# Sample tokens' columns laid out side by side and turned over the full array

## The chip, the cores and the metric

One core of one Trainium2 chip runs the whole step. The metric is the device time of one execution in microseconds. An inference step is timed with its weights read from memory.

## What is computed

A decoder trunk of two layers over 256 prompt tokens and 32 sample tokens (8 sequences of 4 new tokens). Each layer reads four token mixers from one projection, gates and sums them, and adds a feed-forward part. Cut to what the change touches:

```python
def gla_recurrence(q, k, v, log_a, s0):        # A, in chunks of 64 tokens (4 for samples)
    bcum = cumsum(log_a); q_in = q * exp(bcum)
    att = where(causal, q_in @ (k * exp(-bcum)).T, 0)
    o = att @ v + q_in @ s
    s_new = exp(b_last) * s + (k * exp(b_last - bcum)).T @ v
def gmlp_spatial(v, w_s, b_s):                 # B, 128-position chunks, 4 channel groups
    s = tril(w_s[g]) @ v[g] + b_s
def trunk_layer(x, ...):
    z = rmsnorm(x) @ w_in + b_in               # a_q, a_k, a_v, ..., b_v, ..., d_q, d_k, d_v
    o_b = gelu(b_u) * gmlp_spatial(layernorm(gelu(b_v)), ...)
    x = x + (sum_b sigmoid(xn @ w_gate_b) * (o_b @ w_branch_b)) @ w_out
    x = x + swiglu(rmsnorm(x))
```

Everything is float32; results are kept at float32 accuracy.

## The kernel before, in words

Features lie on the 128 partitions and the 288 tokens (256 prompt, then 32 sample) on the columns. `z` holds 34 tiles of 128 features x 288 tokens (`A_K`, `A_V` the keys and values of the linear attention, `B_V` the gMLP values, `D_K` the attention keys), `gate` 32 more. Weights stream in blocks of 128 x 1024 through a ring of four slots: SP loads `raw`, ScalarE rounds it to `w_hi` (L916), GpSimd (`lo_part`, L1771) or VectorE (L1282) subtracts to `w_lo`, and TensorE runs three products per 128 x 128 unit (L442, L443, L447), 24 a block, some 3.2 us. ScalarE drains a block's bank (L921, L927) and then rounds the block three further on. In the first 70 blocks of a layer (34 of `z`, 32 of gates, 4 of branches) nearly all subtractions are GpSimd's.

The mixers are cut into steps and slipped between blocks. `STEP` is an order written out by hand: a step runs on TensorE and ScalarE once the block counter (`place`) has reached its number; VectorE works in a fixed order of its own, in which `CONV_RUNS` says how many pairs of convolution taps (L1365) come before each mixer step. Engines meet only through semaphores.

The steps that matter, each once a layer:

- Value turn (`v_turn`): the sample part of the four value tiles, 128 features x 32 tokens each, has to lie with tokens on the partitions, four copies one under another. `four_rows` makes each copy by a product with the identity into one group of 32 output partitions (L457): 16 products. Eight turns of the prompt's halves follow (L602), then the block's successor.
- ScalarE before it: `tok_copied` (L987 to L992, the last of them the q copies `q_smp`), then the exponentials of the first softmax (L1006).
- Key operation: VectorE multiplies the keys by `e_last` in place (L1498), 2 x 288 columns, behind L1492 and L1495.
- Key turn (`k_turn`): four turns of the prompt's keys (L627), `four_rows` for the two sample key tiles (8 products, L457), and four products that put the values of one head each into one group (L632). Waits for `k_last_done`, the key operation.
- Behind the key operation on VectorE: eight convolution taps (L1365), a memset (L1500), the masking of the attention (L1507, L1512), which `chunks` on TensorE waits for (`att_done`; L640, L652), then `k_own` (L1515), `q_own` (L1518, L1520), more taps and the state copy (L1530), on which `chunk1` waits (L661).
- gMLP: ScalarE scales (L1117), TensorE turns eight prompt halves (L743) and makes four products in groups for the samples (L745) and four for the corner of the spatial weights (L750, 4 columns each). VectorE spreads the corner to a block diagonal (L1591).

Of the kernel before, what the change touches and what calls it, by code (L numbers as in the profile page):

```python
# [27 lines left out]
P = 128  # L28
# [59 lines left out]
for _name, _n in (("eps6", 1), ("eps5", 1), ("heads", TS), ("of_head", P), ("ident", P), ("upper", P), ("band", 2 * P),  # L88
                  ("new", 2 * (P + TS)), ("seg", T), ("cos", T), ("sin", T),
                  ("gla", 64), ("gla_s", TS), ("of_b", 4 * DEC_B), ("of_4", 2), ("rep", TS), ("spread", P)):  # L90
    CONST_AT[_name] = _cols
    _cols += _n
# [47 lines left out]
def trunk_program(nc, dram):  # L140
# [3 lines left out]
    with ctx:  # L144
# [57 lines left out]
        def c(name, n=None, i=0):  # L202
# [22 lines left out]
            .rearrange("p (a n) -> p a n", a=2)  # L225
        v_tok_s = work[:, 2304:2816]
        k_tok = work[:, 2816:3328].rearrange("p (a n) -> p a n", a=2)
        k_tok_s = work[:, 3328:3584]
# [4 lines left out]
        old_out = work[:, 2048:2304]  # L233
        gla_o = z[:, A_Q:A_Q + 4, :]
        c_sq = z[:, C_G:C_G + 4, :]
        g_sq = work[:, 0:4 * T].rearrange("p (c t) -> p c t", t=T)
# [96 lines left out]
        def _(sp):  # L333
# [44 lines left out]
            for l in range(DEPTH):  # L378
# [18 lines left out]

                sp.wait_ge(E("gv_done"), 4 * (l + 1))
                sp.dma_start(row("gmlp_v", l).rearrange("p (c t) -> p c t", c=4), z[:, B_V:B_V + 4, SEQ:T]).then_inc(stored, 16)
# [35 lines left out]
        def _(pe):  # L435
# [13 lines left out]
            def split_mm(out, slot, u, rh, rl, start, stop):  # L449

                hi_mm(out, slot, u, rh, rl, start)
                return lo_mm(out, slot, u, rh, stop)

            def four_rows(bank, i, src):

                for j in range(4):
                    mm = pe.matmul(ps[TS * j:TS * j + TS, bank, i * P:(i + 1) * P], src, c("ident"), start=True, stop=True)  # L457
                return mm

# [9 lines left out]
            def mixers(l, l1):  # L469
# [44 lines left out]
                for half in range(2):  # L514
                    if half:
                        yield from at("smp_scores")
                        pe.wait_ge(kv_in, l1 * 32)
                        pe.wait_ge(E("q_smp"), l1)
                        for b in range(DEC_B):
                            g = slice(TS * (b % 4), TS * (b % 4) + TS)  # L520
                            col = (b // 4) * (P + TS)
                            pe.matmul(ps[g, 6, col:col + P], q_smp[:, b, :], k_hist[:, b * P:(b + 1) * P], start=True, stop=True)
                        for b in range(DEC_B):
                            g = slice(TS * (b % 4), TS * (b % 4) + TS)
                            col = (b // 4) * (P + TS) + P
                            mm = pe.matmul(ps[g, 6, col:col + TS], q_smp[:, b, :], z[:, D_K, SEQ:T], start=True, stop=True)
                        mm.then_inc(E("smp_scores"), 1)
                        yield from at("scores1")
                        pe.wait_ge(E("prob0_in"), l1)
# [65 lines left out]
                for t in (A_R - 2, A_R - 1):  # L595
                    wait_drained(pe, l, TZ + t)
                for h in range(4):
                    four_rows(6, h, z[:, A_V + h, SEQ:T])
                pe.wait_ge(E("prompt_od"), l1)
# [29 lines left out]
                for k in range(2):  # L629
                    four_rows(3, k, z[:, A_K + k, SEQ:T])  # L630
                for h in range(4):
                    mm = pe.matmul(ps[TS * h:TS * h + TS, 3, 2 * P:3 * P], z[:, A_V + h, SEQ:T], c("ident"), start=True, stop=True)  # L632
                mm.then_inc(E("k_turned"), 1)
                yield from at("chunks")
# [105 lines left out]
                for g in range(4):  # L740
                    pe.wait_ge(E("gv_done"), 4 * l + g + 1)
                    for a in range(2):
                        pe.transpose(ps[:, 4 + a, g * P:(g + 1) * P], z[:, B_V + g, a * P:(a + 1) * P], c("ident"))  # L743
                for g in range(4):
                    mm = pe.matmul(ps[TS * g:TS * g + TS, 6, 0:P], z[:, B_V + g, SEQ:T], c("ident"), start=True, stop=True)  # L745
                mm.then_inc(E("gv_turned"), 1)

                pe.wait_ge(E("w_sp_masked"), l1)
                for g in range(4):
                    mm = pe.matmul(ps[TS * g:TS * g + TS, 7, 0:DEC_T], c("rep", TS)[0:P], w_sp[:, g, 0:DEC_T],  # L750
                                   start=True, stop=True)
                mm.then_inc(E("corner"), 1)
                yield from at("mixed")
# [145 lines left out]
        def _(act):  # L899
# [60 lines left out]
            def mixers(l, l1):  # L960
# [29 lines left out]
                for kvh in range(2):  # L990
                    r = slice(64 * kvh, 64 * kvh + 64)
                    ins = act.activation(q_smp[r, :, 16 * kvh:16 * kvh + 16].rearrange("p b (j t) -> p b j t", j=4),  # L992
                                         z[r, D_Q:D_Q + 4, SEQ:T].rearrange("p j (b t) -> p b j t", b=DEC_B), ACT.Copy)
                ins.then_inc(E("q_smp"), 1)
                for blk, src, sums in ((0, prob0, "exp0"), (1, prob1, "exp1")):
                    if blk:
# [118 lines left out]
                for k in range(4):  # L1115
                    act.wait_ge(E("gm_scaled"), 4 * l + k + 1)
                    act.activation(z[:, B_V + k, :], z[:, B_V + k, :], ACT.Identity, scale=p("gmlp_g", k),  # L1117
                                   bias=p("gmlp_b", k)).then_inc(E("gv_done"), 1)
                yield from at("gv_copied")
                act.wait_ge(E("gv_turned"), l1)  # L1120
# [145 lines left out]
        def _(dve):  # L1266
# [150 lines left out]
            def mixers(l, l1, conv_steps):  # L1417
# [79 lines left out]
                dve.wait_ge(E("k_neg_done"), l1)  # L1497
                dve.tensor_tensor(z[:, A_K:A_K + 2, :], z[:, A_K:A_K + 2, :], e_last, ALU.mult).then_inc(E("k_last_done"), 1)  # L1498
                yield
# [3 lines left out]
                for par in range(2):  # L1503
                    for odd in range(2):
                        r = slice(64 * odd, 64 * odd + 64)
                        for hp in range(2):
                            dve.tensor_tensor(attz[r, 2 * hp + par, :, 64 * odd:64 * odd + 64],  # L1507
                                              ps[r, 4 + par, hp * P:(hp + 1) * P].rearrange("p (a i) -> p a i", a=2),
                                              c("gla", 64)[r].unsqueeze(1).to_broadcast([64, 2, 64]), ALU.mult)
                    for h in (par, 2 + par):  # L1510
# [66 lines left out]
            def gmlp(l, l1):  # L1577
# [12 lines left out]
                dve.wait_ge(E("corner"), l1)  # L1590
                dve.tensor_tensor(w_bd[:, :].rearrange("p (g t) -> p g t", t=DEC_T),  # L1591
                                  ps[:, 7, 0:DEC_T].unsqueeze(1).to_broadcast([P, 4 * DEC_B, DEC_T]),
                                  c("of_b", 4 * DEC_B).unsqueeze(2).to_broadcast([P, 4 * DEC_B, DEC_T]), ALU.mult)\
                    .then_inc(E("w_bd_done"), 1)
# [213 lines left out]
def constants():  # L1808
# [33 lines left out]
    put("sin", sin)  # L1842
    put("gla", (i[:, None] % 64) <= np.arange(64)[None, :])
    put("gla_s", np.tile((s[:, None] // DEC_T == s[None, :] // DEC_T) & (s[:, None] <= s[None, :]), (4, 1)))
# [4 lines left out]
    put("spread", np.broadcast_to(i[:, None] % TS == 0, (P, P)))  # L1849
    put("rep", np.arange(P)[:, None] == s[None, :] % DEC_T)  # L1850
    return t
# [96 lines left out]
```

## Time and profile before

| | |
|---|---|
| median of 3 runs | 1085.18 us (1085.07 to 1085.5) |
| span of the profiled execution | 1083.3 us |
| TensorE (PE) busy | 1077.8 us, 99% |
| VectorE (DVE) busy | 704.7 us, 65% |
| ScalarE (ACT) busy | 592.6 us, 55% |
| GpSimd (POOL) busy | 452.5 us, 42% |
| granted TensorE clock | 1.000, that is 2.4 GHz |
| memory traffic | 168 GB/s over the span |
| chain that ended last | 98% TensorE, 1% DMA |

How to read it: the profile is one execution; PE are matmul records and PEld the weight loads that run beside them. Records of pipelined matmuls overlap, so the distance of their starts tells what one costs and the length of a record doesn't. A float32 product shows as two records, a turn as one, and the products of the blocks (on rounded parts) as one each. The idle time in brackets at the end of a row is that of the engine just before the group, with who ended it. A record of VectorE or GpSimd can hold time in which the instruction had begun and stood.

### The profile page before, as it was taken

What the parts mean: (1) busy time and instruction counts of PE and PEld (TensorE: products, weight loads), DVE (VectorE), ACT (ScalarE), POOL (GpSimd) and SP (SyncE); (2) the same over time, 40 slices, a digit from 0 to 9 for tenths busy, and PEclk for the clock granted to TensorE, in tenths of its full rate; (3) what the DMA queues carried; (4) which work ended last, traced back from release to release, by engine and by line L of the source; (5) the groups of instructions that cost most, each with busy time, mean ns of one, the idle gap of its engine ahead of it and who ended that gap; (6) DMA issues with size and microseconds to landing.
All of it is one profiled execution on the core that took longest, in us unless ns stands there. A gap on an engine that the chain in (4) does not pass through costs nothing.

```text
span 1083.3 us, 20521 instructions
## 1 busy us (share of the span) xinstructions
PE 1077.8 (99%) x8563; PEld 1054.7 (97%) x8563; DVE 704.7 (65%) x1019; ACT 592.6 (55%) x900; POOL 452.5 (42%) x251
## 2 busy tenths in 40 slices
PE   9999999999999999999999999999999999999999
PEld 8999989999999999999999998999999999999998
DVE  7698689565875555555549756795567765555543
ACT  6655674778455444444446456657765464444431
POOL 2777655673732111101177866656737221111000
PEclk9999999999999999999999999999999999999999
DMA  8755444454555765555544545534454655455552
GB/s 266 280 174 164 148 141 133 122 153 155 175 171 191 209 204 190 170 164 171 178 152 155 168 154 152 155 118 139 154 156 155 213 174 175 157 169 163 178 170 85
DMA packets 62492, 181.46 MB, mean 168 GB/s; under 512 B 16544, under 2 KB 19232, under 8 KB 61728
## 3 DMA queue, kind: packets, MB, share of 16 engines
q1 hardware_dynamic: 61392, 176.07, 52.8%
q10 hardware_dynamic: 1008, 4.08, 1.0%
q8 instruction: 68, 1.11, 0.4%
q14 instruction: 24, 0.20, 0.1%
HBM read 174.90 MB, written 7.27 MB: 168 GB/s over the span
## 4 chain that ended last, share of the span: by engine, by line
PE 98%; DMA 1%; ACT 0%; POOL 0%; DVE 0%; SPq 0%; issue 0%; POOLq 0%
PE ps L442 31%; PE ps L447 30%; PE ps L443 30%; DMA x<-in_x 1%; PE ps L462 0%; PE ps L640 0%; PE ps L533 0%; PE ps L758 0%; PE ps L583 0%; PE ps L457 0%; PE ps L661 0%; PE ps L652 0%; PE ps L591 0%; PE ps L499 0%; PE ps L729 0%; PE ps L485 0%
## 5 line engine op out<-in xcount | busy, mean ns | idle before, releaser
L442 PE MATMUL ps<-x_hi,w_hi 128*128 128x288 f32 x1952 | 582.9, 299 | 1.4 <-DVE x_lo L1297 0.5
L443 PE MATMUL ps<-x_lo,w_hi 128*128 128x288 f32 x1952 | 575.8, 295 | 0.0
L447 PE MATMUL ps<-x_hi,w_lo 128*128 128x288 f32 x1952 | 574.0, 294 | 0.0
L916 ACT ACTIVATE w_hi<-raw 128x1024 fp32r<-128x1024 f32 x314 | 325.8, 1051 | 143.9 <-PE ps L447 128.5
L1771 POOL TENSOR_TENSOR w_lo<-raw,w_hi 128x1024 fp32r<-128x1024 f32 x129 | 332.3, 2588 | 161.7 <-ACT w_hi L916 161.1
L442 PEld LDWEIGHTS ps<-x_hi,w_hi 128*128 128x128 f32 x1952 | 365.8, 187 | 9.2 <-issue 6.2
L447 PEld LDWEIGHTS ps<-x_hi,w_lo 128*128 128x128 f32 x1952 | 367.5, 188 | 0.0
L443 PEld LDWEIGHTS ps<-x_lo,w_hi 128*128 128x128 f32 x1952 | 366.5, 188 | 0.4
L1282 DVE TENSOR_TENSOR w_lo<-raw,w_hi 128x1024 fp32r<-128x1024 f32 x185 | 232.1, 1256 | 119.0 <-ACT w_hi L916 119.0
L1795 POOL TENSOR_TENSOR work<-work,rs 128x288 f32<-128x288 f32 x44 | 35.8, 814 | 237.8 <-ACT work L1243 237.8
L447 PE MATMUL ps<-h_hi,w_lo 128*128 128x288 f32 x352 | 104.4, 296 | 0.0
L442 PE MATMUL ps<-h_hi,w_hi 128*128 128x288 f32 x352 | 104.0, 296 | 0.0
L443 PE MATMUL ps<-h_lo,w_hi 128*128 128x288 f32 x352 | 102.6, 292 | 0.0
L1365 DVE SCALAR_TENSOR_TENSOR ps<-hist_p,prm,ps 128x256 f32<-128x256 f32 x240 | 96.7, 481 | 0.3
L1243 ACT ACTIVATE work<-work 128x288 f32<-128x288 f32 x44 | 19.6, 445 | 107.8 <-DVE work L1726 107.8
L1790 POOL TENSOR_TENSOR zg<-zg 128x288 f32<-128x288 f32 x48 | 53.1, 1130 | 48.6 <-DVE zg L1686 48.5
L921 ACT ACTIVATE zg<-ps,prm 128x288 f32<-128x288 f32 x52 | 25.9, 499 | 79.9 <-PE ps L447 79.9
L1756 POOL TENSOR_TENSOR work<-work 128x288 f32<-128x288 f32 x21 | 25.7, 1225 | 100.2 <-ACT work L1150 100.2
L443 PEld LDWEIGHTS ps<-h_lo,w_hi 128*128 128x128 f32 x352 | 67.1, 191 | 0.0
L442 PEld LDWEIGHTS ps<-h_hi,w_hi 128*128 128x128 f32 x352 | 66.1, 188 | 0.0
L447 PEld LDWEIGHTS ps<-h_hi,w_lo 128*128 128x128 f32 x352 | 66.0, 187 | 0.0
L927 ACT ACTIVATE zg<-ps,prm 128x288 f32<-128x288 f32 x64 | 31.7, 496 | 56.9 <-PE ps L447 56.7
(258 smaller groups left out, 1053.9 us busy)
## 6 DMA issues: line engine op xcount, KB each, us to landing
raw<-in_w_up SPq DMA_DIRECT2D x88, 512.0 KB, 4.0
raw<-in_w_z SPq DMA_DIRECT2D x66, 512.0 KB, 3.7
raw<-in_w_gate SPq DMA_DIRECT2D x64, 512.0 KB, 3.5
raw<-in_w_branch SPq DMA_DIRECT2D x32, 512.0 KB, 3.5
raw<-in_w_down SPq DMA_DIRECT2D x32, 512.0 KB, 3.6
raw<-in_w_out SPq DMA_DIRECT2D x16, 512.0 KB, 3.5
raw<-in_w_down SPq DMA_DIRECT2D x16, 384.0 KB, 3.3
kv<-in_state ACTq DMA_DIRECT2D x2, 1024.0 KB, 4.8
```

What stands on the lines that cost most here:

```text
L442: pe.matmul(out, wh, rh, start=start, stop=False)
L443: pe.matmul(out, wh, rl, start=False, stop=False)
L447: return pe.matmul(out, w_lo[:, slot, u * UNIT:(u + 1) * UNIT], rh, start=False, stop=stop)
L916: act.activation(w_hi[:, slot, :], raw[:, slot, :], ACT.Copy).then_inc(hi_done, 1)
L921: ins = act.activation(z[:, t, :], ps[:, t % 2, 0:T], ACT.Identity, bias=p("b_in", t))
L927: act.activation(gate[:, t, :], ps[:, t % 2, 0:T], ACT.Identity, bias=p("b_gate", t)).then_inc(bank_free[t % 2], 1)
L1282: dve.tensor_tensor(w_lo[:, slot, :], raw[:, slot, :], w_hi[:, slot, :].bitcast(f32), ALU.subtract)\
L1365: ins = dve.scalar_tensor_tensor(out=acc, in0=src, scalar=w, in1=acc, op0=ALU.mult, op1=ALU.add)
L1756: pool.tensor_tensor(sq[:, 0, :], sq[:, 0, :], sq[:, k, :], ALU.add).then_inc(squares, 1)
L1771: pool.tensor_tensor(w_lo[:, slot, :], raw[:, slot, :], w_hi[:, slot, :].bitcast(f32), ALU.subtract).then_inc(lo_pool, 1)
L1790: pool.tensor_tensor(gate[:, d, :], gate[:, d, :], gate[:, t, :], ALU.add).then_inc(summed, 1)
L1795: pool.tensor_tensor(gate_s[:, k % 2, :], gate_s[:, k % 2, :], rs[:, :], ALU.mult).then_inc(gate_ready, 1)
```

## The change

The sample columns are laid out four times side by side in spare room first, so that a 128 x 128 square can be turned in one go:

- ScalarE, behind the q copies: `v_four` (four values tiles, each four times, 512 columns) and `v_flat` (the four tiles once, 128 columns), both into the last gate tiles. TensorE's value turn is four turns of `v_four` in place of 16 products; `q_smp` now counts two a layer.
- VectorE: the key operation is cut in two. First `k_four`, the sample keys times `e_last`, four times side by side (256 columns, over the room of `v_four`, so it waits for `v_turned`); then the prompt's 512 columns in place. The key turn uses two turns of `k_four` for eight products and one of `v_flat` for four.
- ScalarE, behind the gMLP scaling: waits for its own four scalings and lays the four sample parts out as `gv_flat`; `gv_done` counts five a layer. TensorE turns it once in place of four products.
- The corner of the spatial weights is one product, 16 columns wide with the constant `rep` widened to 128 columns, in place of four; VectorE's block-diagonal operation reads it accordingly. The mask `gla` is dropped, and columns of `upper` are read for it.

```diff
-                  ("gla", 64), ("gla_s", TS), ("of_b", 4 * DEC_B), ("of_4", 2), ("rep", TS), ("spread", P)):
+                  ("gla_s", TS), ("of_b", 4 * DEC_B), ("of_4", 2), ("rep", P), ("spread", P)):
...
+        scratch = zg[:, NZ + 3 * KC + 2:NZ + 3 * KC + 4, :].rearrange("p a t -> p (a t)")
+        v_four = scratch[:, 0:4 * P].rearrange("p (h r n) -> p h r n", h=4, r=4)
+        k_four = scratch[:, 0:2 * P].rearrange("p (k r n) -> p k r n", k=2, r=4)
+        flat_end = zg[:, NZ + 4 * KC - 4:NZ + 4 * KC, :].rearrange("p a t -> p (a t)")[:, 1024:1024 + P]
+        v_flat = flat_end.rearrange("p (h n) -> p h n", h=4)
...
+        gv_flat = z[:, D_K, 0:P].rearrange("p (g n) -> p g n", g=4)
...
-                sp.wait_ge(E("gv_done"), 4 * (l + 1))
+                sp.wait_ge(E("gv_done"), 5 * l + 4)
...
-            def four_rows(bank, i, src):
-
-                for j in range(4):
-                    mm = pe.matmul(ps[TS * j:TS * j + TS, bank, i * P:(i + 1) * P], src, c("ident"), start=True, stop=True)
-                return mm
-
...
+                pe.wait_ge(E("q_smp"), 2 * l1)
                 for h in range(4):
-                    four_rows(6, h, z[:, A_V + h, SEQ:T])
+                    pe.transpose(ps[:, 6, h * P:(h + 1) * P], v_four[:, h].rearrange("p r n -> p (r n)"), c("ident"))
...
                 for k in range(2):
-                    four_rows(3, k, z[:, A_K + k, SEQ:T])
-                for h in range(4):
-                    mm = pe.matmul(ps[TS * h:TS * h + TS, 3, 2 * P:3 * P], z[:, A_V + h, SEQ:T], c("ident"), start=True, stop=True)
-                mm.then_inc(E("k_turned"), 1)
+                    pe.transpose(ps[:, 3, k * P:(k + 1) * P], k_four[:, k].rearrange("p r n -> p (r n)"), c("ident"))
+                pe.transpose(ps[:, 3, 2 * P:3 * P], v_flat.rearrange("p h n -> p (h n)"), c("ident")).then_inc(E("k_turned"), 1)
...
-                for g in range(4):
-                    mm = pe.matmul(ps[TS * g:TS * g + TS, 6, 0:P], z[:, B_V + g, SEQ:T], c("ident"), start=True, stop=True)
-                mm.then_inc(E("gv_turned"), 1)
+                pe.wait_ge(E("gv_done"), 5 * l1)
+                pe.transpose(ps[:, 6, 0:P], gv_flat.rearrange("p g n -> p (g n)"), c("ident")).then_inc(E("gv_turned"), 1)
 
                 pe.wait_ge(E("w_sp_masked"), l1)
-                for g in range(4):
-                    mm = pe.matmul(ps[TS * g:TS * g + TS, 7, 0:DEC_T], c("rep", TS)[0:P], w_sp[:, g, 0:DEC_T],
-                                   start=True, stop=True)
-                mm.then_inc(E("corner"), 1)
+                pe.matmul(ps[:, 7, 0:4 * DEC_T].rearrange("p (g t) -> p g t", g=4), c("rep"), w_sp[:, :, 0:DEC_T],
+                          start=True, stop=True).then_inc(E("corner"), 1)
...
+                for t in (A_R - 2, A_R - 1):
+                    wait_drained(act, l, TZ + t)
+                samples = z[:, A_V:A_V + 4, SEQ:T]
+                act.activation(v_four, samples.unsqueeze(2).to_broadcast([P, 4, 4, TS]), ACT.Copy)
+                act.activation(v_flat, samples, ACT.Copy).then_inc(E("q_smp"), 1)
...
+                act.wait_ge(E("gv_done"), 5 * l + 4)
+                act.activation(gv_flat, z[:, B_V:B_V + 4, SEQ:T], ACT.Copy).then_inc(E("gv_done"), 1)
...
-                dve.tensor_tensor(z[:, A_K:A_K + 2, :], z[:, A_K:A_K + 2, :], e_last, ALU.mult).then_inc(E("k_last_done"), 1)
+                dve.wait_ge(E("v_turned"), l1)
+                dve.tensor_tensor(k_four, z[:, A_K:A_K + 2, SEQ:T].unsqueeze(2).to_broadcast([P, 2, 4, TS]),
+                                  e_last[:, :, SEQ:T].unsqueeze(2).to_broadcast([P, 2, 4, TS]), ALU.mult)
+                dve.tensor_tensor(z[:, A_K:A_K + 2, 0:SEQ], z[:, A_K:A_K + 2, 0:SEQ], e_last[:, :, 0:SEQ], ALU.mult)\
+                    .then_inc(E("k_last_done"), 1)
...
-                                              c("gla", 64)[r].unsqueeze(1).to_broadcast([64, 2, 64]), ALU.mult)
+                                              c("upper", 64, 64 * odd)[r].unsqueeze(1).to_broadcast([64, 2, 64]), ALU.mult)
...
-                dve.tensor_tensor(w_bd[:, :].rearrange("p (g t) -> p g t", t=DEC_T),
-                                  ps[:, 7, 0:DEC_T].unsqueeze(1).to_broadcast([P, 4 * DEC_B, DEC_T]),
-                                  c("of_b", 4 * DEC_B).unsqueeze(2).to_broadcast([P, 4 * DEC_B, DEC_T]), ALU.mult)\
+                dve.tensor_tensor(w_bd[:, :].rearrange("p (g b t) -> p g b t", g=4, t=DEC_T),
+                                  ps[:, 7, 0:4 * DEC_T].rearrange("p (g t) -> p g t", g=4).unsqueeze(2)
+                                  .to_broadcast([P, 4, DEC_B, DEC_T]),
+                                  c("of_b", 4 * DEC_B).rearrange("p (g b) -> p g b", g=4).unsqueeze(3)
+                                  .to_broadcast([P, 4, DEC_B, DEC_T]), ALU.mult)\
                     .then_inc(E("w_bd_done"), 1)
...
-    put("rep", np.arange(P)[:, None] == s[None, :] % DEC_T)
+    put("rep", i[:, None] == i[None, :] % DEC_T)
```

## Rows read from the trace of the kernel before

**Rows 1.** The page, chain that ended last, share of the span by engine

```profile
PE 98%; DMA 1%; ACT 0%; POOL 0%; DVE 0%; SPq 0%; issue 0%; POOLq 0%
```

**Rows 2.** Order of time (start us, length us, count), TensorE, value turn

```profile
141.11 0.65 PE L591 MATMUL ps<-lr,w_a 128*128 128x288 f32 x2
141.69 1.08 PE L457 MATMUL ps<-cst,zg 128*32 128x128 f32 x32
142.70 1.09 PE L602 MATMUL ps<-cst,zg 128*128 128x128 f32 x8
143.55 0.38 PE L442 MATMUL ps<-x_hi,w_hi 128*128 128x288 f32 x1
```

**Rows 3.** Order of time, TensorE, key turn

```profile
167.05 0.60 PE L627 MATMUL ps<-cst,zg 128*128 128x128 f32 x4
...
168.37 0.40 PE L442 MATMUL ps<-x_hi,w_hi 128*128 128x288 f32 x1
```

**Rows 4.** Order of time, TensorE, gMLP turn and corner

```profile
253.39 1.03 PE L743 MATMUL ps<-cst,zg 128*128 128x128 f32 x8
...
254.75 0.40 PE L442 MATMUL ps<-zg_r,w_hi 128*128 128x288 f32 x1
```

**Rows 5.** Order of time, TensorE, small products with full weights

```profile
190.61 0.38 PE L689 MATMUL ps<-work 128*128 128x128 f32 x2
...
191.20 0.38 PE L442 MATMUL ps<-x_hi,w_hi 128*128 128x288 f32 x1
```

**Rows 6.** Order of time, ScalarE, three places

```profile
110.68 0.50 ACT L921 ACTIVATE zg<-ps,prm 128x288 f32<-128x288 f32 x1 [1.21 <-PE ps L447]
...
141.14 0.59 ACT L1034 ACTIVATE zg<-ps 128x512 f32<-128x512 f32 x1
...
251.19 2.19 ACT L1117 ACTIVATE zg<-zg,prm 128x288 f32<-128x288 f32 x4 [0.53 <-DVE zg L1401]
```

**Rows 7.** Order of time, VectorE: a wait before, and around the key operation

```profile
125.88 1.56 DVE L1411 TENSOR_TENSOR small<-small 128x2 f32<-128x2 f32 x1 [7.82 <-ACT small L1002]
...
161.96 0.76 DVE L1495 TENSOR_TENSOR work<-zg,work 128x576 f32<-128x576 f32 x1
162.82 2.80 DVE L1498 TENSOR_TENSOR zg<-zg,work 128x576 f32<-128x576 f32 x1
165.54 3.22 DVE L1365 SCALAR_TENSOR_TENSOR ps<-hist_p,prm,ps 128x256 f32<-128x256 f32 x8
...
171.39 0.39 DVE L1512 TENSOR_TENSOR work<-ps,cst 32x32 f32<-32x32 f32 x2
...
175.76 0.42 DVE L1530 COPY state<-ps 128x256 f32<-128x256 f32 x1
```

**Rows 8.** Order of time, GpSimd, around the key operation

```profile
162.62 2.38 POOL L1771 TENSOR_TENSOR w_lo<-raw,w_hi 128x1024 fp32r<-128x1024 f32 x1 [2.06 <-ACT w_hi L916]
164.96 2.91 POOL L1771 TENSOR_TENSOR w_lo<-raw,w_hi 128x1024 fp32r<-128x1024 f32 x1
...
173.39 2.38 POOL L1771 TENSOR_TENSOR w_lo<-raw,w_hi 128x1024 fp32r<-128x1024 f32 x1 [2.22 <-ACT w_hi L916]
```

**Rows 9.** Order of time, VectorE and GpSimd, in layer 1

```profile
687.72 0.42 DVE L1484 TENSOR_TENSOR work<-work 128x256 f32<-128x256 f32 x1
...
687.73 2.68 POOL L1771 TENSOR_TENSOR w_lo<-raw,w_hi 128x1024 fp32r<-128x1024 f32 x1 [0.80 <-ACT w_hi L916]
...
688.06 2.40 DVE L1486 TENSOR_TENSOR work<-work 128x32 f32<-128x32 f32 x1
```

**Rows 10.** Groups: count, busy us, mean ns, idle us before; weight loads

```profile
L640 PEld LDWEIGHTS ps<-attz,zg 128*128 128x128 f32 x32 | 3.7, 191 | 0.5 <-DVE work L1512 0.5
```

**Rows 11.** Order of time, state steps, both layers

```profile
177.71 0.61 PE L661 MATMUL ps<-qz,state 128*128 128x128 f32 x4
...
710.95 0.41 DVE L1530 COPY state<-ps 128x256 f32<-128x256 f32 x1
...
713.67 0.61 PE L661 MATMUL ps<-qz,state 128*128 128x128 f32 x4
```

More of the change, by code:

```diff
@@ L517, in mixers @@
                         pe.wait_ge(kv_in, l1 * 32)
-                        pe.wait_ge(E("q_smp"), l1)
+                        pe.wait_ge(E("q_smp"), 2 * l + 1)
                         for b in range(DEC_B):
@@ L740, in mixers @@
                 for g in range(4):
-                    pe.wait_ge(E("gv_done"), 4 * l + g + 1)
+                    pe.wait_ge(E("gv_done"), 5 * l + g + 1)
                     for a in range(2):
                         pe.transpose(ps[:, 4 + a, g * P:(g + 1) * P], z[:, B_V + g, a * P:(a + 1) * P], c("ident"))
-                for g in range(4):
-                    mm = pe.matmul(ps[TS * g:TS * g + TS, 6, 0:P], z[:, B_V + g, SEQ:T], c("ident"), start=True, stop=True)
-                mm.then_inc(E("gv_turned"), 1)
+                pe.wait_ge(E("gv_done"), 5 * l1)
+                pe.transpose(ps[:, 6, 0:P], gv_flat.rearrange("p g n -> p (g n)"), c("ident")).then_inc(E("gv_turned"), 1)
                 pe.wait_ge(E("w_sp_masked"), l1)
-                for g in range(4):
-                    mm = pe.matmul(ps[TS * g:TS * g + TS, 7, 0:DEC_T], c("rep", TS)[0:P], w_sp[:, g, 0:DEC_T],
-                                   start=True, stop=True)
-                mm.then_inc(E("corner"), 1)
+                pe.matmul(ps[:, 7, 0:4 * DEC_T].rearrange("p (g t) -> p g t", g=4), c("rep"), w_sp[:, :, 0:DEC_T],
+                          start=True, stop=True).then_inc(E("corner"), 1)
                 yield from at("mixed")
@@ L1842, in constants @@
     put("sin", sin)
-    put("gla", (i[:, None] % 64) <= np.arange(64)[None, :])
     put("gla_s", np.tile((s[:, None] // DEC_T == s[None, :] // DEC_T) & (s[:, None] <= s[None, :]), (4, 1)))
```

## Prediction, made before the changed kernel was run

> **What bounds the kernel now.** First I read the chain of work that ended last: 98% of it is TensorE's own work [rows 1]. So time saved on TensorE is saved in the end, and a wait put into its stream is added in full. Next is the order of time at the three places where TensorE turns sample columns: the value turn [rows 2], the key turn [rows 3], and the gMLP turn with its corner product [rows 4]. The starts count there, since the durations overlap. Last come ScalarE, VectorE and GpSimd around them [rows 6 to 9], because the change splits a VectorE operation that TensorE waits for.
>
> The profiled execution spans 1083.3 us; the median of the runs is 1085.18 us, 1.9 us more, which I take as constant. Each layer does every step once, so sums are per layer, then doubled. Times are those of layer 0 in the trace of before, unless said otherwise.
>
> **TensorE: products in column groups against turns over the full array.** A float32 product leaves two records, a turn (transpose) one.
> Value turn [rows 2]: the last two records of L591 start at 141.11 and, 0.24 later, at 141.35; full-array work could go on at 141.59. L457 starts at 141.69 and L602 at 142.70, so the 32 records with both changes of array layout cost 1.11 us. The 8 turns of L602 take from 142.70 to 143.55, 0.107 us each; four more cost 0.43. Saved: 1.11 - 0.43 = 0.68 us. The next condition, ScalarE's L1034, is met at 141.14 + 0.59 = 141.73 [rows 6]; the turns it guards would start at 142.02, so it stays hidden by 0.3.
> Key turn [rows 3]: 167.05 to 168.37 is 1.32 us; seven turns are 0.75. Saved: 0.57.
> gMLP [rows 4]: 253.39 to 254.75 is 1.36 us. Nine turns are 0.96. The corner becomes one product, two records with 128x128 weights and 16 columns; no such product is in the trace. The nearest are L689 and L693 (128x128 weights, 128 and 64 columns): six records in 191.20 - 190.61 = 0.59 us, 0.10 each [rows 5]. I take 0.21 for two, the ends are 0 and 0.5. Saved: 1.36 - 1.17 = 0.19.
> On TensorE alone that is 1.44 us a layer, 2.9 us in all: 1082.3 us.
>
> The saving is small because the groups run side by side: the 32 records of L457 lie within 1.01 us, where 32 at 0.107, one after another, would take 3.4 [rows 2]. The Trainium skill (TensorE: Matmul & The Clock Gate, Part 3: Packing small matmuls) gives a measured 2.38 times for three column tiles, not three. By an estimate from that page, 3.2 times for four, the removed products would be dearer by a fifth and the TensorE saving about 3.5 us; the rows decide for 2.9.
>
> **ScalarE.** It gains a 128x512 and a 128x128 copy behind the q copies, and a 128x128 copy behind the gMLP scaling. L1034, of the first size, takes 0.59 [rows 6]; I take 0.75 us for the pair, ends 0.5 and 1.0. ScalarE idles 1.21 us ahead of its drain at 110.68 [rows 6], which comes next after the exponentials and the drain before it: hidden. Behind it VectorE's first softmax comes later by 0.7 us or, where it meets GpSimd, by some 2.5 more; VectorE idles 7.82 us ahead of L1411 [rows 7]. Hidden.
> The gMLP copy waits for ScalarE's own scaling, over at 251.19 + 2.19 = 253.38 [rows 6], and ends near 253.7. TensorE gets to that turn at 253.39 + 0.85 = 254.24. Hidden by 0.5; the drain behind it is put off by 0.3, at worst 0 to 0.3 us for TensorE. SP's changed wait only follows the new counts. The constants grow by 32 columns, 16 KB of 181 MB. The block-diagonal product and the mask taken from another constant keep their sizes. All these: nothing.
>
> **VectorE: the key operation becomes two.** Here I expect the gain to be lost. L1498 multiplies 576 columns, starts at 162.82 and takes 2.80 us, though L1495, of the same size, takes 0.76 [rows 7]. GpSimd's subtraction starts at 162.62 and takes 2.38, to 165.00; L1498 ends 0.62 later. GpSimd's next has its record from 164.96, but takes 2.91 [rows 8]. So L1498 stands until GpSimd's instruction is over, and GpSimd's next stands for 0.5 us until L1498 is done: they take turns. All of them have both inputs in SBUF.
> The new pair is k_four, 256 columns (A), then the prompt's 512 columns (B), both with both inputs in SBUF. A starts when L1498 did, and stands until 165.00. VectorE costs about 1.06 ns a column (0.76 - 0.42 us over 320 columns, L1495 and L1484, rows 7, 9), so A is 0.34 shorter than L1498. GpSimd's second instruction waits already. Who is next, it or B? Rows 9 have the pattern, in layer 1: L1484 starts at 687.72, GpSimd's record starts at 687.73 and takes 2.68, some 0.3 over its usual 2.38, and L1486, 32 columns, starts at 688.06 and takes 2.40. The waiting GpSimd instruction went between two VectorE instructions that follow each other, and the second stood for its whole length. So GpSimd runs from 165.13 to 167.53, and B ends 0.62 - 0.07 later, at 168.08 instead of 165.62: 2.46 us later.
> The Trainium skill (SBUF — State Buffer, Who interferes with whom) says that a VectorE instruction with two SBUF inputs contends with a GpSimd instruction that reads SBUF, and that the one issued first holds the shared port for all of its length. The trace agrees (2.40 us for L1486's 32 columns); that the older request also goes ahead of B is how I read it, and rows 9 are the evidence.
>
> What waits: TensorE's key turn could start at 167.05 and now starts near 168.25, a wait of 1.2 us. But behind B on VectorE stand eight convolution steps (165.54, 3.22 us) and the masking of the attention, up to L1512 at 171.39 + 0.39 = 171.78, without a gap [rows 7]. TensorE's L640 waits for that even now, 0.5 us in two layers [rows 10]. So VectorE paces L640: the 0.57 saved at the key turn is worth nothing, and L640 starts 2.46 us later. With the other two savings: 2.46 - 0.68 - 0.19 = 1.59 us a layer, 3.2 us in all.
> A second meeting: L1515, the next on VectorE, has two SBUF inputs and moves from 171.8 to 174.27. GpSimd's instruction of 173.39 [rows 8] follows TensorE's block after the key turn, which starts 0.63 later: 174.02. It is first by 0.25 us, and L1515 ends 2.0 us later still. VectorE's L1530 (175.76 + 0.42, rows 7) would end at 180.6; TensorE's L661 (177.71, rows 11) would be ready at 180.1: about 0.6 us with the signal in layer 0. In layer 1 L1530 starts at 710.95 and L661 at 713.67 [rows 11], room enough, with perhaps 0.1 at a later step. The margin is small; I take 0.7, ends 0 and 1.5.
> Sum: 3.2 + 0.7 = 3.9, a span of 1087.2 and a time of 1089.1 us.
>
> **The rivals.** (a) GpSimd doesn't come between A and B. Then VectorE does 768 columns instead of 576 and one more start: 0.25 us later. The key turn (1.3 us of room) doesn't notice, L640 starts 0.25 later; per layer 0.25 - 0.68 - 0.19 = -0.62, in all -1.2: 1084.0 us. For it: no row shows exactly this order of three. Against it: rows 9. (b) L640's wait goes as well, because VectorE gets through earlier: all of TensorE's 2.9 us is gained, 1082.3 us. Against it stands VectorE's gapless work up to L1512. Both end on the other side. The point that decides is GpSimd's start against A's: if A started before 162.62, it would pass at once, B would stand until 165.0, and (a) would come out. Both starts hang on one row of ScalarE's work, so I expect the 0.2 us to hold. (c) A further loss: ScalarE's added work reaches TensorE at the gMLP turn, and the second meeting costs its upper end: 0.3 us more there and 0.8 here, 1090.2 us. (d) The change doesn't do what it says, the turns cost as much as the products and nothing else moves: 1085.2. Rows 2 speak against it, 1.11 us against 0.43.
>
> **How the numbers follow.** Forecast 0.63, (c) 0.06, (a) 0.16, (d) 0.03, (b) 0.12. A measurement of this kernel can tell about 0.2%, 2.2 us, from no change. Slower by more: forecast and (c), 0.69. Within: (a) and (d), 0.19. Faster: (b), 0.12. The range reaches down to (a), 1083.8, and up to 1090.1; (b) and (c) are left out. The forecast's own range is 1087.9 to 1090.1.
>
> **What would show it.** In the new profile the first turn of the value step follows L591 without a gap; the key turn waits for VectorE by about 1.2 us and L640 by about 2 us in each layer; A lasts about 2.4 us and B about 2.9, and GpSimd's record between them 2.6 to 2.8. I am wrong if B lasts 0.7 us right behind A (then (a)), if GpSimd's instruction starts after A, or if L640 starts without a wait.

## The result, and the profile after

| | before | after |
|---|---|---|
| median | 1085.18 us | 1089.98 us (1089.8 to 1091.39, 5 runs) |
| ratio to before, 95% interval | | 1.0047 (1.0036 to 1.0057) |
| span of the profiled execution | 1083.3 us | 1089.6 us |
| granted TensorE clock of the executions | 1.000 | 0.998 in four, 0.997 in the profiled one |

The change makes the kernel slower by 0.47%. The page of after says little of it: TensorE is busy for 1.1 us more in a span that is 6.3 us longer.

```profile
PE 1078.9 (99%) x8439; PEld 1057.3 (97%) x8439; DVE 721.7 (66%) x1021; ACT 595.1 (55%) x906; POOL 451.0 (41%) x251
```

The list of waits of after names the place (TensorE's line, who was waited for, us in total, times, longest). The kernel before had none of the first two lines in its list of PE's waits; of L639, which was L640, it had 0.5 us on the weight loads [rows 10].

```profile
PE ps L639 <- DVE work L1519: 4.0, 2, 2.0
PE ps L628 <- DVE zg L1504: 1.9, 2, 0.9
PE ps L760 <- DVE zg_r L1618: 1.2, 1, 1.2
```

L628 is the key turn, L639 the product behind the masking. VectorE in order of time (start us, length us) answers to rows 7:

```profile
161.38 0.76 DVE L1498 TENSOR_TENSOR work<-zg,work 128x576 f32<-128x576 f32 x1
162.23 2.46 DVE L1502 TENSOR_TENSOR zg<-zg,work 128x256 f32<-128x256 f32 x1
164.62 2.88 DVE L1504 TENSOR_TENSOR zg<-zg,work 128x512 f32<-128x512 f32 x1
167.42 3.22 DVE L1368 SCALAR_TENSOR_TENSOR ps<-hist_p,prm,ps 128x256 f32<-128x256 f32 x8
...
173.27 0.39 DVE L1519 TENSOR_TENSOR work<-ps,cst 32x32 f32<-32x32 f32 x2
173.70 2.48 DVE L1522 TENSOR_TENSOR work<-work,cst 128x512 f32<-128x512 f32 x1
```

GpSimd beside it answers to rows 8:

```profile
162.03 2.38 POOL L1780 TENSOR_TENSOR w_lo<-raw,w_hi 128x1024 fp32r<-128x1024 f32 x1 [2.04 <-ACT w_hi L912]
...
164.38 2.57 POOL L1780 TENSOR_TENSOR w_lo<-raw,w_hi 128x1024 fp32r<-128x1024 f32 x1
```

L1502 is A, L1504 is B. A stands until GpSimd's first instruction ends at 162.03 + 2.38 = 164.41. GpSimd's second takes 2.57 us, some 0.2 more than the first, because it waits for A; it runs to 166.95, and B stands for that whole time. Without GpSimd B takes 0.68 us (below).

TensorE at the value turn (rows 2 before) and at the gMLP turn (rows 4 before):

```profile
140.66 1.24 PE L591 MATMUL ps<-lr,w_a 128*128 128x288 f32 x4
141.74 0.60 PE L599 MATMUL ps<-cst,zg 128*128 128x128 f32 x4
142.18 1.04 PE L603 MATMUL ps<-cst,zg 128*128 128x128 f32 x8
142.97 0.38 PE L448 MATMUL ps<-x_hi,w_hi 128*128 128x288 f32 x1
...
256.86 1.03 PE L742 MATMUL ps<-cst,zg 128*128 128x128 f32 x8
257.74 0.27 PE L744 MATMUL ps<-cst,zg 128*128 128x128 f32 x1
257.84 0.29 PE L747 MATMUL ps<-w_sp,cst 128*128 128x16 f32 x2
257.99 0.38 PE L448 MATMUL ps<-zg_r,w_hi 128*128 128x288 f32 x1
```

The twelve turns take 141.74 to 142.97, 1.23 us, and the gMLP part 256.86 to 257.99, 1.13 us instead of 1.36: TensorE does save what the change promises.

Then there is the clock. The table by stage of after, right behind L639's wait in either layer (start and end, length, then busy time of PE, PEld, DVE, ACT and POOL, granted clock, DMA share, GB/s):

```profile
174.00:177.50 3.50, 3.50 (x24) 3.27 (x27) 3.38 (x6) 0.00 (x0) 1.63 (x1) 0.52 0.26 33
713.00:716.50 3.50, 3.50 (x28) 3.27 (x31) 3.38 (x5) 0.00 (x0) 1.67 (x1) 0.57 0.17 29
```

A granted clock of 0.52 means that nearly the whole stretch ran at 1.2 and not at 2.4 GHz. L639's sixteen records last 3.42 and 3.17 us there (1.95 to 2.05 where the clock is whole):

```profile
173.72 3.42 PE L639 MATMUL ps<-attz,zg 128*128 128x128 f32 x16 [2.00 <-DVE work L1519]
...
712.76 3.17 PE L639 MATMUL ps<-attz,zg 128*128 128x128 f32 x16 [1.99 <-DVE work L1519]
```

Before, the mean granted clock of the whole execution was 1.000.

### The profile page after: what moved, and what is told of

Same layout as the page of the kernel before. It is cut to its first block and busy times, and to the rows that moved or that the text cites. A ratio compares the mean times of both kernels' runs of the same rounds, so it can differ in the third digit from the quotient of the medians.

```text
span 1089.6 us, 20285 instructions
## 1 busy us (share of the span) xinstructions
PE 1078.9 (99%) x8439; PEld 1057.3 (97%) x8439; DVE 721.7 (66%) x1021; ACT 595.1 (55%) x906; POOL 451.0 (41%) x251
```

## Experiments

The theory after the result: (T1) GpSimd's subtraction comes between the two halves of the key operation and moves VectorE's row of work by 2.46 us a layer; (T2) what is lost beyond that is TensorE's clock, which falls in L639's wait. Rivals: the new instructions are slow by themselves (their repeated columns, their number), or another part of the change costs the time. The ratios below are to the kernel before, run beside each on the same chip. Line numbers shift a little from version to version: "L639" stands for the first product behind the masking also where a row has L640, L642 or L646.

**The keys' part undone.**

```diff
 # in the changed kernel
-dve.tensor_tensor(k_four, ...); dve.tensor_tensor(z[:, A_K:A_K + 2, 0:SEQ], ...)
+dve.tensor_tensor(z[:, A_K:A_K + 2, :], z[:, A_K:A_K + 2, :], e_last, ALU.mult)
-pe.transpose(ps[:, 3, k * P:(k + 1) * P], k_four[:, k]...)
+four_rows(3, k, z[:, A_K + k, SEQ:T])
 # four_rows defined again, the wait for v_turned taken out
```

> The changed kernel with the key operation whole again (one VectorE instruction of 576 columns) and the sample keys turned by products in column groups; value turn, gMLP turn and corner stay changed. Theory (two VectorE instructions let GpSimd's subtraction in between, 2.4 us, and TensorE's clock falls to 1.2 GHz in the waits that follow): 0.57 us of waiting at most is left of the rest, TensorE keeps 0.68 + 0.19 us a layer, 1.7 us in all: 1083.4 us, both waits on the key operation gone, L640's wait as before (0.25 us a layer) or up to 0.4, granted clock 1.000. Rival (the turns over the full array or ScalarE's copies are what costs): the value and gMLP parts keep their share of the loss, so above 1086.5 us.

1083.24 us (1082.94 to 1083.4), ratio 0.9983 (0.9974 to 0.9991), clock 1.000 in all runs. The value and gMLP parts are a gain, 1.9 us where 1.7 was expected; the loss is in the keys' part.

**The keys' part alone, on the kernel before.**

```diff
 # in the kernel before
-dve.tensor_tensor(z[:, A_K:A_K + 2, :], z[:, A_K:A_K + 2, :], e_last, ALU.mult)
+dve.wait_ge(E("v_turned"), l1)
+dve.tensor_tensor(k_four, ...); dve.tensor_tensor(z[:, A_K:A_K + 2, 0:SEQ], ...)
-four_rows(3, k, z[:, A_K + k, SEQ:T])
+pe.transpose(ps[:, 3, k * P:(k + 1) * P], k_four[:, k]...)
```

> The kernel before with the key part of the change alone: the key operation in two instructions and the two sample key tiles turned from the laid-out copy; values, gMLP and corner as before. Theory: L640 starts 2.4 us later a layer, 4.9 us in all, and the clock falls for a stretch at least once, 1.7 us each time: 1091.8 to 1093.5 us. Rival (the loss is spread over all parts): between 1085.5 and 1089 us.

1090.39 us (1090.1 to 1090.93), ratio 1.005 (1.0036 to 1.0064): 5.2 us, which is 2 x 2.46 and 0.3. So T1 holds in size, but the clock stayed at 1.000 in all runs, against what was expected. Its waits (L642 is L639, L629 the key turn):

```profile
PE ps L642 <- DVE work L1518: 3.1, 2, 1.5
PE ps L629 <- DVE zg L1503: 1.9, 2, 0.9
```

The wait of 0.9 is that of after, but the other is 1.5 instead of 2.0 (the four products by head are still in groups there, and TensorE comes later). So the clock kept its level behind a wait of 1.5 us here and fell behind one of 2.0 us in after. The two kernels differ in more than that; filling the waits of after (below) tests whether its fall hangs on them.

**GpSimd's second subtraction waits for the key operation.**

```diff
 # in the changed kernel, GpSimd's loop over the blocks b
+if b == 45:
+    pool.wait_ge(E("k_last_done"), l1)
 if not lo_on_vector(l * BLOCKS + b):
     lo_part(l * BLOCKS + b)
```

> The changed kernel, and GpSimd waits for the key operation before the second of the two subtractions that meet it (the one that had come between the two VectorE instructions). Theory: the first instruction still stands for the first subtraction (2.4 us), the second follows at once and takes 0.7 us; L640 starts 0.2 to 0.3 us later than before; 1084.0 us, clock 1.000. Rival (two instructions with their repeated columns are slow by themselves): the second still takes 2.9 us and the time stays near 1090 us.

1084.37 us (1083.76 to 1084.74), ratio 0.9992 (0.9983 to 1.0001). VectorE, then GpSimd, in order of time:

```profile
161.69 2.46 DVE L1502 TENSOR_TENSOR zg<-zg,work 128x256 f32<-128x256 f32 x1
164.07 0.68 DVE L1504 TENSOR_TENSOR zg<-zg,work 128x512 f32<-128x512 f32 x1
```
```profile
164.83 2.41 POOL L1780 TENSOR_TENSOR w_lo<-raw,w_hi 128x1024 fp32r<-128x1024 f32 x1 [0.97 <-DVE zg L1504]
```

The same B takes 0.68 us as soon as GpSimd does not come between. The rival of slow instructions falls. L639 still waits 1.0 us in either layer, and the granted clock was 1.000 in all eleven executions.

**Both subtractions wait.** The same edit with `b == 44`.

> The changed kernel, and GpSimd waits for the key operation before the first of the two subtractions that meet it, so before both. Theory: the two VectorE instructions take 0.4 and 0.7 us, VectorE is some 1.8 us earlier than before, L640's wait goes away and all of TensorE's saving is kept: 1082.3 us, clock 1.000, the subtractions themselves late by 1.3 us and hidden. Rival (slow by themselves): near 1090 us. Second rival (GpSimd's late subtraction makes TensorE wait for its weights): above 1084 us, with waits on L1780 in the trace.

1081.32 us (1080.89 to 1081.71), ratio 0.9965 (0.9952 to 0.9977); in a second set of runs (below) 1081.19 us. This beats the kernel before by 0.35%.

```profile
162.41 0.43 DVE L1502 TENSOR_TENSOR zg<-zg,work 128x256 f32<-128x256 f32 x1
162.75 0.69 DVE L1504 TENSOR_TENSOR zg<-zg,work 128x512 f32<-128x512 f32 x1
163.35 3.23 DVE L1368 SCALAR_TENSOR_TENSOR ps<-hist_p,prm,ps 128x256 f32<-128x256 f32 x8
```
```profile
163.52 7.25 POOL L1780 TENSOR_TENSOR w_lo<-raw,w_hi 128x1024 fp32r<-128x1024 f32 x3 [3.35 <-DVE zg L1504]
```

A and B take 0.43 and 0.69, L639 doesn't wait, and the subtractions, put off and then run in a row, keep nobody waiting. I had expected 1082.3. Half of the difference is the 0.25 us a layer that L640 waited before and that I had left out of that sum. Another 0.3 is in the turns, which save more than forecast: the key turn is over in 0.68 us (from 166.64 to 167.32) where it took 1.32 before and 0.75 was forecast.

```profile
166.64 0.60 PE L628 MATMUL ps<-cst,zg 128*128 128x128 f32 x4
...
167.32 0.38 PE L448 MATMUL ps<-x_hi,w_hi 128*128 128x288 f32 x1
```

With 0.71 and 0.23 at the other two places that is 1.58 us a layer and not 1.44.

**The two waits filled.** Products that nobody reads keep TensorE at work while it would wait; 7 ahead of the key turn, 15 ahead of L639.

```diff
 # in the changed kernel, TensorE, behind yield from at("k_turn") and at("chunks")
+for _ in range(7):    # 15 in the second place
+    pe.matmul(ps[:, 6, 0:T], ones_r[:, :], x_hi[:, 0, :], start=True, stop=True)
```

> The changed kernel with products that nobody reads put into TensorE's two waits on the key operation, 7 ahead of the key turn (0.9 us) and 15 ahead of L639 (2.0 us), each shorter than the wait it fills. Theory (what went beyond 3.2 us of loss is TensorE's clock, which falls to half after it stood idle twice in a short stretch; 3.4 us at 1.2 GHz lose 1.7): granted clock 1.000 in all runs, 3.1 us over the kernel before plus up to 0.6 from the second meeting: 1088.3 to 1088.9 us. Rival (the clock's fall costs nothing, because TensorE waits for VectorE anyway): no faster than the changed kernel's 1089.98 us.

1088.77 us (1088.59 to 1088.96), ratio 1.0032 (1.0019 to 1.0045), clock 1.000 in all runs. More work on TensorE made the kernel 1.2 us faster than the changed one (1089.98), and 1.7 us faster than its second set (1090.48, below). The two intervals of the ratio overlap, but the single times don't: the slowest here is 1088.96, the fastest of the changed kernel's ten 1089.18. L646 is L639 here:

```profile
166.06 1.09 PE L629 MATMUL ps<-x_hi,ones_r 128*128 128x288 f32 x7
...
171.18 2.15 PE L640 MATMUL ps<-x_hi,ones_r 128*128 128x288 f32 x15
173.32 2.05 PE L646 MATMUL ps<-attz,zg 128*128 128x128 f32 x16
...
179.54 0.71 PE L667 MATMUL ps<-qz,state 128*128 128x128 f32 x4 [0.17 <-DVE state L1544]
...
183.37 0.67 PE L658 MATMUL ps<-zg,work 64*64 64x128 f32 x16
...
737.48 0.75 PE L465 MATMUL ps<-work,ones_r 128*128 128x288 f32 x2 [0.26 <-DVE work L1387]
```

L646 still starts when VectorE lets it, but its records take 2.05 instead of 3.42. Behind it L667 waits for the state copy, the second meeting of the forecast (`k_own`, L1522 in after, takes 2.48 where it took 0.69). In layer 1 it shows later, at L465, which waits for VectorE's L1387. From L646 to the second start of L658 TensorE takes 10.05 us (173.32 to 183.37) where the kernel before took 9.59 (171.84 to 181.43); in layer 1, from L646 to the gMLP turn, 82.07 (711.23 to 793.30) against 81.53. So the second meeting costs 0.46 and 0.54 us, 1.0 in all. In after nothing waited there: TensorE at half its clock came late itself. The same stretch takes 11.19 us in layer 0 of after (173.72 to 184.91), 1.1 more than here. So a fall of 3.4 us, in which TensorE loses 1.7, costs less than that, because part of it falls together with what VectorE would have cost anyway.

**Only the longer wait filled, and only the shorter one.** The same edit, at `chunks` alone, then at `k_turn` alone.

> The same with the 15 products ahead of L639 alone. Theory a (the longer wait alone lets the clock fall): clock 1.000, time as with both filled. Theory b (the two waits together do it): the clock still falls now and then after the first, and the time lies between, 1088.5 to 1089.8 us.

1088.69 us (1088.65 to 1089.05), ratio 1.0032 (1.002 to 1.0045), clock 1.000 in all runs, though L633's 0.9 us of waiting are back.

> The changed kernel with the 7 products ahead of the key turn alone; the wait of 2.2 us at L639 stays empty. If the long wait alone lets the clock fall: granted clock 0.998 or 0.997 and 1089.8 to 1091.4 us, as the changed kernel. If both waits are needed: clock 1.000 and 1088.7 us.

1090.9 us (1090.49 to 1091.49), ratio 1.0053 (1.004 to 1.0067), clock 0.997 in four runs and 0.998 in one. The clock falls with L639's wait alone; that at the key turn isn't needed for it. Whether it has a part is open: here the clock fell in 9 of 10 layers, in the two sets of the changed kernel in 11 of 20.

**The changed kernel again.**

> The changed kernel again, beside the one above on the same chip: 1090 us, granted clock 0.998 in most runs (one fall of 3.4 us, 1.7 us lost) and 0.997 in some (one in either layer).

1090.48 us (1089.18 to 1091.49), ratio 1.0048 (1.0035 to 1.0061). Its five executions show three cases, the first of them not expected: no fall (clock 1.000), a span of 1087.4; one fall (0.998), 1088.1, 1088.7 and 1088.7; two (0.997), 1089.7. In the profiled one, with 0.998, the first layer kept its clock and the second did not:

```profile
172.00:178.00 6.00, 4.56 (x47) 4.27 (x48) 5.81 (x14) 0.92 (x1) 2.35 (x1) 1.00 0.39 133
711.00:717.00 6.00, 5.69 (x43) 5.14 (x44) 5.80 (x12) 0.00 (x0) 2.23 (x1) 0.72 0.30 91
```
```profile
173.44 2.05 PE L639 MATMUL ps<-attz,zg 128*128 128x128 f32 x16 [2.00 <-DVE work L1519]
...
711.31 2.99 PE L639 MATMUL ps<-attz,zg 128*128 128x128 f32 x16 [1.98 <-DVE work L1519]
```

From L639 to the second start of L651 the first layer takes 10.02 us (173.44 to 183.46), as with the waits filled. The same wait of 2.0 us stands in both layers, so the wait alone doesn't decide whether the clock falls; what else does is open. One fall costs 0.7 to 1.3 us of span (1.7 was expected), two 2.3.

**The kernel before, with GpSimd's two subtractions put off.** The `b == 44` edit on the kernel before.

> The kernel before, and GpSimd waits for the key operation before the two subtractions that meet it. Theory: L1498 takes 0.76 us and not 2.80, VectorE is 2 us earlier, but TensorE only has its 0.25 us a layer at L640 to win: 1084.6 us. Rival (GpSimd out of the way is what made the version with both subtractions late fast, not the turns): 1081.5 to 1082.5 us.

1084.55 us (1084.2 to 1085.07), ratio 0.9994 (0.9985 to 1.0003). The key operation goes from 2.80 to 0.76 us, and L640 no longer waits in the trace, which is worth 0.25 us a layer. The 0.6 us measured fit that, though the interval takes in 1:

```profile
162.80 0.76 DVE L1498 TENSOR_TENSOR zg<-zg,work 128x576 f32<-128x576 f32 x1
```

So in the version with both subtractions put off the gain is the turns'; moving GpSimd only lets it through.

**The keys laid out by ScalarE.** One key operation on VectorE, then a ScalarE copy makes `k_four`.

```diff
 # in the changed kernel; DVE has the one instruction of the kernel before
+yield from at("k_laid")        # ScalarE, place 42
+act.wait_ge(E("k_last_done"), l1)
+act.activation(k_four, z[:, A_K:A_K + 2, SEQ:T].unsqueeze(2).to_broadcast([P, 2, 4, TS]), ACT.Copy)\
+    .then_inc(E("k_laid"), 1)
+pe.wait_ge(E("k_laid"), l1)    # TensorE, ahead of the key turn
```

> The changed kernel with the key operation whole again, in one VectorE instruction, and the sample keys laid out four times by a ScalarE copy behind it, in a stretch in which ScalarE idles 2.8 us; all turns as changed. Theory: the VectorE instruction stands 2 us as before, the copy takes 0.4 us and the key turn does not wait; TensorE arrives at L639 0.57 us sooner than before and waits 0.8 us there, so the key turn's saving is lost: 1083.3 us, as with the keys' part undone. Rival (the turns of the keys are worth their 0.57 us): 1082.2 us.

1084.29 us (1083.84 to 1084.81), ratio 0.9991 (0.9982 to 1.0). The key turn doesn't wait, but L640 does, 0.7 us a layer: all that TensorE saves at the key turn it spends there. It is 1 us above the expectation. TensorE, then VectorE:

```profile
166.27 0.60 PE L629 MATMUL ps<-cst,zg 128*128 128x128 f32 x4
...
171.06 2.05 PE L640 MATMUL ps<-attz,zg 128*128 128x128 f32 x16 [0.69 <-DVE work L1520]
```
```profile
172.31 2.14 DVE L1528 COPY work<-qz 128x64 f32<-128x64 f32 x2
```
```profile
177.31 0.71 PE L661 MATMUL ps<-qz,state 128*128 128x128 f32 x4 [0.21 <-DVE state L1538]
...
732.82 0.75 PE L462 MATMUL ps<-work,ones_r 128*128 128x288 f32 x2 [0.27 <-DVE work L1385]
```

The same two copies took 0.29 us in after; coming at another time they meet GpSimd too, and VectorE is 1.8 us later behind them. TensorE pays for that at two places. Against the version with the keys' part undone, where the copies took 0.30 us, it falls back by 0.5 us around L661 in layer 0 and by 0.5 us up to the gMLP turn in layer 1, with a wait at L462; that is the missing 1 us.

**The same, with VectorE's work in another order.**

```diff
-CONV_RUNS = (..., 12, 3, 4, 3, 1, ...,  11, 2, 4, 2, 3, ...)
+CONV_RUNS = (..., 12, 3, 2, 5, 1, ...,  11, 2, 2, 4, 3, ...)
```

> As the version with the keys laid out by ScalarE, and in either layer four of the convolution taps that stand between the key operation and the masking on VectorE are moved behind the masking (1.6 us). Theory (VectorE's row of work up to L1519 paces L639, whatever the reason for its lateness): L639's wait is gone and TensorE keeps all: 0.68 + 0.57 + 0.19 + 0.25 us a layer, 3.4 us in all, 1081.8 us, the same as with the subtractions put off. Rival (only GpSimd's place matters): 1083.3 us, as without the moved taps.

1082.02 us (1081.9 to 1082.41), ratio 0.997 (0.9959 to 0.9982). L640's wait is gone from the list, and 2.3 us are won without touching GpSimd. What paces L640 is VectorE's row of work, for whatever reason it is late. Not all of the 2.3 us is L640's wait (0.8 us a layer): the copies of L1528 no longer meet GpSimd and take 0.30 us again, while `k_own` stands for part of a subtraction (1.47 us instead of 0.69).

> The version in which GpSimd waits for the key operation before both subtractions, again, beside the one above on the same chip: 1081.3 us as in its first runs (1080.89 to 1081.71).

1081.19 us (1080.78 to 1081.67), ratio 0.9962 (0.9948 to 0.9976), the fastest version found: 4.2 us under the kernel before beside it (1085.4).

## Why the prediction was right in direction and short in size

Forecast 1089.1 us, range 1083.8 to 1090.1; measured 1089.98, and by the ratio 0.47% above before, which is 1090.3 and just outside.

- TensorE's savings: 0.68, 0.57 and 0.19 us a layer were forecast. The value turn: from L591's first start to the first product of the block it took 3.02 us (140.53 to 143.55) and takes 2.31, so 0.71. The key turn: 1.32 us became 0.68, so 0.64. gMLP: 0.23; the corner, for which the trace had no row, costs 0.15 for its two records, under the 0.21 taken. That is 1.58 us a layer, and with L640's 0.25 it is 3.7 in all; the versions in which nothing waits gained 3.4 to 4.2. The three places alone give 3.2 us, above the rows' 2.9. The difference isn't dearer products in groups: the 32 records of L457 start in eight batches of four, 0.11 us apart, which is the distance of full-array turns, so the four groups run side by side in full. The prediction's estimate of about 3.5 us, from the figure of the Trainium skill (TensorE: Matmul & The Clock Gate, Part 3: Packing small matmuls) for three column tiles, would have needed a factor of 3.2 for four; the trace decides against it.
- ScalarE's copies hidden: right, nobody waits for them.
- The key operation: A was forecast at 2.4 and took 2.46, B at 2.9 and took 2.88, GpSimd between them at 2.6 to 2.8 and took 2.57. L639 starts at 173.72; L640's 171.84 plus 2.46, less the 0.71 saved before it, and 0.13 by which this execution was later from the start, is 173.72. What was read out of rows 8 and 9 is shown by the two versions in which GpSimd yields. The Trainium skill (SBUF — State Buffer, Who interferes with whom) says that a VectorE instruction with two inputs in SBUF contends with a GpSimd instruction that reads SBUF. The trace agrees: B takes 2.88 us beside GpSimd and 0.68 without it.
- The waits: 1.2 and about 2 us forecast; 0.9 and 2.0 on the matmul records, 1.2 and 2.2 on the weight loads.
- The second meeting: L1522 took 2.48, as forecast, in both layers. Its price can be told where the waits are filled: 0.46 us in layer 0 and 0.54 in layer 1, 1.0 in all. The sum had 0.7, with 0.6 of it in layer 0 and 0.1 in layer 1, so layer 1 was put too low.
- **The step that failed** is the sum itself, "3.2 + 0.7 = 3.9": it priced a wait of TensorE at its length. A term was missing, the clock afterwards, 0.7 to 1.3 us for each fall. With the clock whole the forecast span of 1087.2 is nearly met: 1087.4 in the one execution of after without a fall, 1086.8 to 1087.2 with the waits filled. There is some luck in how near it is: by the traces the 3.2 is 3.0 (2.46 - 0.71 - 0.23, twice) and the 0.7 is 1.0. These 4.0 us and the two falls of the profiled execution (1.1 us each, from the stretches behind L639 in either layer) make 6.2 of the 6.3 us by which its span is longer. The trace of before had no such wait in the middle of a layer and so no row for that term; it should have stood in the range as an open upper end, and case (c), 1090.2 for other reasons, held the right number by accident.
- Rival (a) is what came when GpSimd's second subtraction yields: 1084.4 where 1084.0 was worked out. Rival (b) was put at 1082.3 without L640's own wait of 0.25 us a layer; with both subtractions put off, 1081.3 came.

## What to carry to other kernels

Two short VectorE instructions in place of a longer one can cost a whole GpSimd instruction, if both stand for GpSimd and its next instruction is ready (2.46 us a layer here): look in the trace for an instruction that takes several times what its twin takes, and count how often the new code can meet GpSimd. A wait of the engine that bounds the kernel has to be put at more than its length if its clock may fall behind it (0.7 to 1.3 us more for each fall here). And a saving on that engine is worth something only from the point where the next wait ends: here a semaphore wait on GpSimd, or the keys laid out by ScalarE together with four taps in another place, turned a loss of 0.5% into a gain of 0.3 to 0.4%.

## What the hardware showed that I had not expected

- TensorE's clock fell to 1.2 GHz behind waits of 2.0 us (2.2 between weight loads), in most but not all executions, though the engine had not waited for more than 1.2 us at a time before them. It stayed whole in all five runs with waits of 0.9 and 1.5 us in each layer (the keys' part alone), and in all eleven with waits of 1.0 us (the second subtraction put off). Waits between 1.5 and 2.0 us were not tried.
- Products that nobody reads, put into such a wait, made the kernel 1.2 us faster (1088.77 against 1089.98 us).
- Splitting one VectorE instruction let a whole GpSimd instruction in between: A 2.46 us, GpSimd 2.57, B 2.88, where A and B take 0.43 and 0.69 with GpSimd held back. A copy with one input stood for GpSimd too: two copies of 64 columns took 2.14 us instead of 0.30.
- Column groups are cheap. By an estimate from the rows, at 0.107 us a record and four side by side, the 32 records of the value turn are 0.86 us of the 1.11 that they cost, and the change of the array's layout there and back is the other 0.25. Four turns in their place are 0.43. So about 0.43 of the 0.68 saved by these rows is fewer records, and the rest the layout.
